# A two-layer hybrid encoder on eight cores: one paced list for the moves of x and h, the head norm in six stages, q and k by token quarter, constants between pieces of x, and the first units of one half ahead

### What is the reference?

```python
for l in range(DEPTH):
    x = x + 0.5 * swiglu(rms_norm(x, ffn1_norm[l]), w_gate1[l], w_up1[l], w_down1[l])
    h = rms_norm(x, mix_norm[l])
    qa, ka, va, qm, km, vm, om, gm, gmerge = split(h @ w_in[l])
    # A: 8 query heads of 64, 2 key heads, +-128 tokens, QK-norm, rotary, sink
    y_a = windowed_gqa_with_sink(rope(norm(qa)), rope(norm(ka)), va, sink[l])
    # B: 4 heads of 128, conv + silu on q and k, forward and backward mLSTM by chunks of 128
    hb = mlstm(qm, km, vm, gates) + flip(mlstm(flip(qm), ...))
    mu = mean(hb); var = mean(square(hb - mu))           # the head norm, over the 128 of a head
    y_m = sigmoid(om) * ((hb - mu) * rsqrt(var + eps) * norm_g)
    g_a, g_m = split(sigmoid(gmerge))
    x = x + (g_a * (y_a @ w_a[l]) + g_m * (y_m @ w_m[l])) @ w_out[l]
    x = x + 0.5 * swiglu(rms_norm(x, ffn2_norm[l]), w_gate2[l], w_up2[l], w_down2[l])
    x = rms_norm(x, block_out_norm[l])
```

### Which lines change?

Loads and stores of x and of h (`load_x`, `read_x`, `save_x`, `save_h`, `store_gen`) go into a list `dq`, in pieces of two or four of their eight blocks; one piece is issued after every second dense unit (after each when more than 14 wait), and `dq_need` issues what is left up to a tag where its data or its room is wanted. The head norm of the mLSTM, which was four functions over five steps, is six stages and the transpose over eight steps, with a sum buffer of its own (`hsum`) and its last stages carried into the next head's convolution. The attention's q and k are loaded by four quarters of the tokens, and a score matmul waits for two of the quarters. At the start the constants are issued between the pieces of x, the weights wait for x, and the first half's eight first FFN units run before the second half's. The credit of p2 and some of its step costs change, and the ring of scratch tiles goes from 8 to 7.

```diff
+        dq = []
+        def dq_step():
+            if dq:
+                dq.pop(0)[1]()
+        def dq_need(tag):
+            while any(t == tag for (t, _) in dq):
+                dq_step()
...
-        NT = 8
+        NT = 7
...
-                c.dma("pool", f"w{sl}", wslot[sl][:, 0:n], src, writes=[wslotB[sl]])
+                c.dma("pool", f"w{sl}", wslot[sl][:, 0:n], src, reads=wdep.get(q, ()), writes=[wslotB[sl]])
...
         def save_h(V, s, t5, src, srcB):
             z = SC[s]
-            c.dma("sp", f"sh{t5}", z.h[t5], src, reads=srcB, writes=[z.hB[t5]])
+            def mk(q):
+                def f():
+                    c.dma("sp", f"sh{t5}_{q}", z.h[t5][:, 4 * q:4 * q + 4], src[:, 4 * q:4 * q + 4], reads=srcB[4 * q:4 * q + 4],
+                          writes=[z.hB[t5][q]])
+                return f
+            for q in range(2):
+                dq_add(("sh", s, t5), mk(q))
...
                 if t == 1:
                     need(gm_)
+                    dq_need(("sx", s, 3))
+                    dq_need(("sh", s, 1))
                     start_prologue(nxt)
...
+        def first_loads(V, s):
+            for k, _ in enumerate(load_x(V, s, 0, now=True)):
+                if k < 3:
+                    load_consts((0, 1, 2)[k])
+            for _ in load_x(V, s, 1, now=True):
+                pass
+            wdep[0] = V.xb(0)
+            for k in range(1, 6):
+                wdep[k] = V.xb(1)
...
+                units = [(jj, sub) for jj in range(HJ) for sub in range(2)]
+                if head is not None and half == 0:
+                    units = [(jj, sub) for sub in range(2) for jj in range(4)] + units[8:]
+                    ahead[0] = NW - 4
...
+                        if ui == 2:
+                            head()
...
-            c.dma("sp", "p2k", kr, z.qr[4], reads=z.qrB[4], writes=[krB])
-            for i in range(4):
-                c.dma("sp", f"p2q{i}", qr[:, i], z.qr[i], reads=z.qrB[i], writes=[qrB[i]])
+            for t5 in range(4):
+                tk = slice(t5 * 512, (t5 + 1) * 512)
+                c.dma("sp", f"p2q{t5}", qk[:, :, tk], z.qr[:, :, tk].rearrange("i p t -> p i t"), reads=[z.qrB[b][t5] for b in range(5)],
+                      writes=[qrB[t5]])
...
                 def epi_b(gi):
-                    g = GO[gi]
-                    h4 = cacc[0].rearrange("p (c e) -> p c e", c=4)
-                    c.tt("dve", cacc[0], cacc[0], cacc[1], ALU.add, reads=[caB[1]], writes=[caB[0]])
-                    c.red(sml[:, 2, 0:4], h4, ALU.add, reads=[caB[0]], writes=[smB])
+                    c.tt("dve", hsum, cacc[0], cacc[1], ALU.add, reads=caB, writes=[hsB])
+                    c.red(sml[:, 2, 0:4], h4, ALU.add, reads=[hsB], writes=[smB])
+                def epi_sq(gi):
                     for k in range(4):
-                        c.act(hn[:, k * 128:(k + 1) * 128], h4[:, k], AF.Square, accum_out=sml[:, 3, k:k + 1], reads=[caB[0]],
-                              writes=[hnB, smB])
+                        c.act(junk, h4[:, k], AF.Square, accum_out=sml[:, 3, k:k + 1], reads=[hsB], writes=[jkB, smB])
...
+                stages = {4: epi_a, 5: epi_b, 6: epi_sq, 7: epi_c1, 8: epi_c2, 9: epi_id, 11: epi_d}
...
-                for st in range(26):
+                for st in range(21):
                     gi, k = st // 5, st % 5
...
-                    if k == 0 and gi > 1:
-                        epi_d(gi - 2)
-                    if 0 < gi < 5:
-                        if k == 0:
-                            epi_b(gi - 1)
-                        elif k == 1:
-                            epi_c(gi - 1)
-                    if k == 4 and gi < 4:
-                        epi_a(gi)
+                    for q in range(3, -1, -1):
+                        if st - 5 * q in stages:
+                            stages[st - 5 * q](q)
...
+                post = []
+                for st in range(21, 27):
+                    todo = [(stages[st - 5 * q], q) for q in range(3, -1, -1) if st - 5 * q in stages]
+                    post.append(lambda todo=todo: [f_(q_) for f_, q_ in todo])
...
-            rate = P2_STEPS / (0.92 * pass_cost(i) - 20.0)
+            rate = P2_STEPS / (0.92 * pass_cost(i) - 41.0)
             credit = 0.0
-            for cost in dense(p):
+            for ui, cost in enumerate(dense(p)):
                 bg_step()
+                if ui % 2 or len(dq) > 14:
+                    dq_step()
```

More of the change, by code:

```diff
@@ L480, in build @@
         z.h = dsc(f"h_s{s}", [4, 128, 8, 512], BF16)
-        z.hB = [Buf(f"dh{s}_{t}") for t in range(4)]
+        z.hB = [[Buf(f"dh{s}_{t}_{q}") for q in range(2)] for t in range(4)]
         z.u = dsc(f"u_s{s}", [8, 128, S], BF16)
@@ L522, in build, with load_consts @@
         psP = Rot([(psum[i], psB[i]) for i in (4, 5, 6)])
[L524 to L528, removed]
+        def load_consts(k):
+            key, dst, src = (("cst0", cb, cb_d), ("cst1", par, par_d), ("cst2", cf, cf_d))[k]
+            cstB.writers.append(c.dma("sp", key, dst[:], src[:, :], writes=[Buf(key)]))
         xT = c.sb("xT", [128, 4 * 4096], F32)
@@ L561, in build @@
         rsR = Ring([rsS[:, i * 512:(i + 1) * 512] for i in range(3)], "rstd")
-        P2W = 49700 // 4
+        P2W = 51776 // 4
         p2s = c.sb("p2s", [128, P2W], F32)
@@ L654, in build @@
         wissued = [0]
-        AHEAD = NW - 2
+        ahead = [NW - 2]
+        wdep = {}
         def wget(name):
@@ L686, in need, with dq_add @@
                 bg_step()
+        dq = []
+        def dq_add(tag, f):
+            dq.append((tag, f))
+        def dq_step():
[4 more added lines that the diff above has]
+                dq_step()
         def evac_rr():
@@ L781, in norm_pe, with load_x, delayed @@
             yield
-        def load_x(V, s, t5, parts=1):
-            w = 8 // parts
+        def load_x(V, s, t5, now=False):
             src = x_d[s, t5].rearrange("p (k t) -> p k t", k=8)
-            for q in range(parts):
-                c.dma("sp", f"lx{V.slot(t5)}_{q}", V.x(t5)[:, q * w:(q + 1) * w], src[:, q * w:(q + 1) * w],
-                      writes=V.xb(t5)[q * w:(q + 1) * w])
+            def mk(q):
+                def f():
+                    c.dma("sp", f"lx{V.slot(t5)}_{q}", V.x(t5)[:, 2 * q:2 * q + 2], src[:, 2 * q:2 * q + 2],
+                          writes=V.xb(t5)[2 * q:2 * q + 2])
+                return f
+            for q in range(4):
+                if now:
+                    yield mk(q)()
+                else:
+                    dq_add(("lx", s, t5), mk(q))
+        def delayed(n, tags, g):
+            for _ in range(n):
+                yield
+            for tag in tags:
+                dq_need(tag)
+            yield from g
         outBs = []
@@ L798, in store_gen @@
         def store_gen(V, s, t5):
-            store_x(V, s, t5)
+            for k0 in range(0, 8, 2):
+                dq_add(("st", s, t5), lambda k0=k0: store_x(V, s, t5, k0, k0 + 2))
             yield
@@ L836, in tables, with ffn_tile @@
                     c.dma("sp", f"cs{k % 2}", z.cs[w][:, tok], d2[:, w * 512:(w + 1) * 512], reads=[dB], writes=[z.csB[w][t5]])
-        def ffn_tile(V, f, l, t, down2, hook=None, last=None, fin=None):
+        def ffn_tile(V, f, l, t, down2, hook=None, last=None, fin=None, head=None):
             alias(actB, [b for b in aregion if b not in actB])
             for half in range(2):
-                for jj in range(HJ):
-                    ws, wB = wget(("gu", f, l, half * HJ + jj))
-                    for sub in range(2):
+                units = [(jj, sub) for jj in range(HJ) for sub in range(2)]
+                if head is not None and half == 0:
+                    units = [(jj, sub) for sub in range(2) for jj in range(4)] + units[8:]
+                    ahead[0] = NW - 4
+                got = {}
+                for ui, (jj, sub) in enumerate(units):
+                    if jj not in got:
+                        got[jj] = wget(("gu", f, l, half * HJ + jj))
+                    ws, wB = got[jj]
+                    if head is not None and half == 0:
+                        if ui == 2:
+                            head()
+                        if ui == 7:
+                            ahead[0] = NW - 2
+                    if True:
                         ss_ = slice(sub * 512, (sub + 1) * 512)
@@ L906, in save_x, with f, read_x, mk @@
             z = SC[s]
-            c.dma("sp", f"sx{V.slot(t5)}_{q}", z.x[t5][:, 2 * q:2 * q + 2], V.x(t5)[:, 2 * q:2 * q + 2], reads=V.xb(t5)[2 * q:2 * q + 2],
-                  writes=[z.xB[t5][q]])
-        def read_x(V, s, t5, q):
-            z = SC[s]
-            c.dma("sp", f"lx{V.slot(t5)}_{q}", V.x(t5)[:, 2 * q:2 * q + 2], z.x[t5][:, 2 * q:2 * q + 2], reads=[z.xB[t5][q]],
-                  writes=V.xb(t5)[2 * q:2 * q + 2])
+            def f():
+                c.dma("sp", f"sx{V.slot(t5)}_{q}", z.x[t5][:, 2 * q:2 * q + 2], V.x(t5)[:, 2 * q:2 * q + 2],
```

(177 more changed lines are left out.)

25 lines of the change are left out of this document (11 added, 14 removed).

### Where does the old version spend its time?

How to read it: one execution, slowest core, us unless ns; L and a number is a source line. 1 busy time by engine, 2 the same in 40 slices (tenths; PEclk the granted TensorE clock), 3 DMA queues, 4 the chain that set the end, 5 groups by cost and what they waited for, 6 DMA issues and landing times.

```text
span 5989.6 us, 91519 instructions; the slowest of 8 cores (5964.7 to 5989.6 us)
## 1 busy us (share of the span) xinstructions
PE 5614.4 (94%) x28266; PEld 2613.6 (44%) x28832; DVE 2810.3 (47%) x5247; ACT 2154.8 (36%) x4078; POOL 1561.4 (26%) x2136
## 2 busy tenths in 40 slices
PE   6999898977999999999999999999999899999999
PEld 2444343433444444444444444444444444444444
DVE  2524436555445445444444454453545656455232
ACT  2123543435343244333443242442444433223221
POOL 1012303433112243332211233432312333222110
PEclk9999999998999999999999999999999999999999
DMA  5647645455556454456746444554855544576455
GB/s 125 131 78 162 159 69 97 82 122 144 112 113 117 71 90 78 87 108 132 193 98 127 76 84 76 90 109 71 216 118 112 104 79 85 107 170 123 74 92 114
DMA packets 327691, 657.91 MB, mean 110 GB/s; under 512 B 111792, under 2 KB 180016, under 8 KB 321072
## 3 DMA queue, kind: packets, MB, share of 16 engines
q0 software_dynamic: 124992, 398.38, 41.4%
q1 hardware_dynamic: 202224, 253.63, 13.7%
HBM read 925.98 MB, written 124.26 MB: 175 GB/s over the span
## 4 chain that ended last, share of the span: by engine, by line
PE 80%; DVE 6%; DMA 4%; ACT 4%; issue 4%; POOL 1%; SPq 1%; DVEq 0%; ACTq 0%; POOLq 0%
PE ps L194 79%; ACT p2s L208 3%; DMA u_s<-xT 2%; DVE p2s L214 2%; DVE p2s L211 1%; POOL p2s L211 1%; ACT tring L208 1%; SPq L132 1%; DMA p2s<-qr_s 1%; PE ps L198 1%; DMA cf_s<-cf 1%; DVE xT L214 0%; DVE actS L211 0%; DMA p2s<-u_s 0%; ACT L208 0%
## 5 line engine op out<-in xcount | busy, mean ns | idle before, releaser
L194 PE MATMUL ps<-hH,wring 128*128 128x512 bf16 x14312 | 3302.1, 384 | 64.7 <-ACT tring L208 22.6
L194 PEld LDWEIGHTS ps<-hH,wring 128*128 128x128 bf16 x14656 | 1425.8, 99 | 1717.6 <-issue 133.1
L194 PE MATMUL ps<-actS,wring 128*128 128x512 bf16 x7304 | 1672.1, 381 | 25.2 <-DVE actS L211 15.5
L208 ACT ACTIVATE tring<-ps 128x512 f32<-128x512 f32 (+1 forms) x1104 | 653.6, 594 | 1765.8 <-PE ps L194 1667.8
L211 DVE TENSOR_TENSOR actS<-ps,tring 128x512 bf16<-128x512 f32 x685 | 472.7, 691 | 1354.5 <-PE ps L194 967.7
L194 PEld LDWEIGHTS ps<-actS,wring 128*128 128x128 bf16 x7488 | 722.9, 98 | 844.4 <-issue 39.6
L214 DVE SCALAR_TENSOR_TENSOR xT<-ps,xT 128x512 f32<-128x512 f32 x640 | 440.9, 690 | 550.9 <-PE ps L194 539.8
L211 POOL TENSOR_TENSOR nacc<-nacc,nsq 128x512 f32<-128x512 f32 x360 | 430.4, 1196 | 695.4 <-ACT nsq L208 684.2
L211 POOL TENSOR_TENSOR p2s<-p2s 128x520 bf16<-128x520 bf16 (+2 forms) x256 | 314.4, 1231 | 923.0 <-DVE p2s L234 452.4
L208 ACT ACTIVATE p2s<-p2s 128x128 bf16<-128x128 f32 (+1 forms) x672 | 300.8, 448 | 669.5 <-DVE p2s L214 425.7
L214 DVE SCALAR_TENSOR_TENSOR tring<-tring,ps 128x512 f32<-128x512 f32 x275 | 189.0, 688 | 421.4 <-PE ps L194 327.5
(11 more groups left out here) (79 smaller groups left out, 3105.2 us busy)
## 6 DMA issues: line engine op xcount, KB each, us to landing
wring<-wgu POOLq DMA_DIRECT2D x352, 512.0 KB, 5.8
wring<-wd POOLq DMA_DIRECT2D x264, 352.0 KB, 4.7
x_s<-xT SPq DMA_DIRECT2D x64, 512.0 KB, 7.8
xT<-x_s SPq DMA_DIRECT2D x64, 512.0 KB, 16.0
wring<-wga POOLq DMA_DIRECT2D x64, 384.0 KB, 4.9
wring<-wgm POOLq DMA_DIRECT2D x64, 384.0 KB, 5.6
wring<-wo POOLq DMA_DIRECT2D x48, 512.0 KB, 6.6
wring<-wu POOLq DMA_DIRECT2D x32, 512.0 KB, 9.3
```

The source lines that it names most:

```text
L194: return self.op("pe", lambda e: e.matmul(out, lhsT, rhs, start=start, stop=stop), reads=reads, writes=writes, inc=inc)
L208: return self.op("act", lambda e: e.activation(out=out, in_=in_, func=func, **kw), reads=reads, writes=writes)
```

### How long did it take before?

| | before |
|---|---|
| time, median of 3 runs | 5999.13 us (5993.56 to 6959.18) |
| time of the profiled execution | 5991.27 us |
| its span, slowest core | 5989.6 us (cores 5964.7 to 5989.6) |
| PE (TensorE matmul) busy | 5614.4 us, 94% |
| DVE busy | 2810.3 us, 47% |
| ACT busy | 2154.8 us, 36% |
| POOL busy | 1561.4 us, 26% |
| mean granted TensorE clock, slowest core | 0.977 |
| bytes moved by DMA | 657.91 MB, mean 110 GB/s |

### What was predicted before the run?

TensorE was taken to bound the kernel, 5614.4 of 5989.6 us. Terms of 75, 22, 10, 20 and 15 us sum to 142 (5857 us); less about a fifth, some 114 us, giving 5885 us, range 5815 to 5965.

### Did it help?

New time over old: 0.9639, so faster.

The change makes the kernel faster: 0.9639 of the time before, 95% interval 0.9611 to 0.9667. That is 5779.53 and 5779.75 us against 5993.56 to 5999.13 us, some 216 us, where 114 us were forecast. In the profiled execution of after the second die's cores had a lower granted clock, so all rows of after are those of core 1 on the first die, and where runs are compared by dies the number is the median span of a die whose cores all had the higher clock: 5978 us before, 5764 us after.

What follows compares the result with a forecast made beforehand.

Steps and rivals of the forecast that it cites:

- the head norm: Transposes ending the mLSTM head norm wait 95.0 us for ScalarE, 24 times; spread over eight steps, 75 us should be won.
- the start: First matmul waits until 38.03 us for constants, FFN begins at 52.65; it should begin near 30, winning 22 us.
- the copies into the staging tiles: Copies into u's staging tiles hold TensorE 31.3 us; paced moves keep the SyncE queue free and win 20 us.
- q and k: Attention loads by quarters should take perhaps 10 of the 12.8 us that TensorE waits.
- the clock: Each gap lowers TensorE's clock, 0.75 in the stretch with the longest; fewer gaps should return about 15 us.
- waits that would follow: p2 shares ScalarE and VectorE with dense units, so next waits show; about a fifth off 142 us, leaving some 114.
- The strongest way to the other side: Paced list falls behind, x pieces issued in bursts, waits of six passes grow over 20 us each: 6140 us.

### Why was the prediction right or wrong?

**Direction and start: right, and the norm was rightly named as the largest part. Size: wrong, 114 us forecast, 216 measured.** The measured time, 5780 us, lies below the forecast range of 5815 to 5965.

The prediction added up four waits of TensorE (75 us for the head norm, 22 for the start, 20 for the copies into the staging tiles, 10 for q and k), added 15 for the clock and took 28 off for waits that would follow. The waits are idle time and the clock is busy time, so the measured parts are split in the same way (in us, means of cores 0, 1 and 3, the cores of the first die whose traces hold all 28832 matmuls):

| | idle time | matmul busy time | both |
|---|---|---|---|
| won by the whole change | 164 | 52 | 215 |
| won by the new norm alone, on the kernel before | 99 | 33 | 132 |
| lost with the old norm put back in the changed kernel | 92 | 33 | 125 |
| lost without the pacing | 64 | 10 | 74 |
| lost with the old start | 28 | 1 | 29 |

So three things make up the 101 us between forecast and measurement: idle time, 127 us counted and 164 won; the clock, 15 and 52; and the 28 taken off, which were not due.

**The main cause is the head norm of the mLSTM.** With its new form alone the old kernel took 0.9783 of its time (130 us); with its old form put back the changed kernel lost 126 us of the 216. The prediction counted 75 us, from the row in which the transposes wait 95 us for ScalarE; measured are 92 to 99 us of idle time, and 33 of clock beside them. The step that failed is the pricing of the norm by the one wait that names it. It failed in two ways, which in part cancel, so that it is luck that 75 is not further off. First, the row does not hold the norm alone. The transposes of k in the convolution have the same line and the same tile name; by their place behind each head's loads, about 53 us of the 96 us on core 5 belong to a head's last group (the last four of its sixteen chunks), while the longest single wait, 15.0 us, is one of k. It hangs on a load of u that was late:

```profile
1318.00 0.81 ACT L208 ACTIVATE p2s<-p2s,par_s 128x512 f32<-128x512 bf16 x1 [14.31 <-DMA p2s<-u_s]
...
1321.59 0.59 PE L198 MATMUL ps<-cb_s,p2s 128*128 128x128 bf16 x4 [15.00 <-ACT p2s L208]
```

Second, and larger: the norm's price lay in rows that the prediction gave to nobody. Its steps stood so close in each queue that every engine waited for the one before. This is one head's end before the change, on core 1, in the timeline of all engines:

```profile
1033.50 2.22 DVE L211 TENSOR_TENSOR p2s<-p2s 128x512 f32<-128x512 f32 x1 [0.47 <-POOL p2s L1488]
...
1036.66 0.31 ACT L208 ACTIVATE p2s<-p2s 128x128 bf16<-128x128 f32 x1 [4.46 <-DVE p2s L231]
...
1039.77 1.04 POOL L211 TENSOR_TENSOR p2s<-p2s 128x4 f32<-128x4 f32 x1 [4.61 <-DVE p2s L219]
...
1042.11 2.25 ACT L208 ACTIVATE p2s<-p2s 128x128 bf16<-128x128 f32 x4 [3.57 <-DVE p2s L214]
1044.27 0.58 ACT L208 ACTIVATE tring<-ps 128x512 f32<-128x512 f32 x1
1044.51 0.59 PE L198 MATMUL ps<-cb_s,p2s 128*128 128x128 bf16 x4 [11.37 <-ACT p2s L208]
```

The sum, the squares, the power and the scaling run one after another, 11 us in all, and TensorE stands before the transposes for 11.37 us. ScalarE waits 4.46 and 3.57 us inside the chain, and the dense unit's activation (`tring`) comes only after it, at 1044.27; the PSUM bank that it reads stays taken till then. The Trainium skill, PSUM — Partial Sum Buffer, section "Engine vs sequencer instructions", says that the queues of ScalarE, VectorE and GpSimd are strict FIFO; the trace agrees: that activation runs only behind the four scalings, although TensorE's last matmul before it had ended at 1033.13 us.

Over the whole run ScalarE was idle for 376 us ahead of the norm's instructions before the change, 96 us with the new norm alone, and 98 us after the whole change. On core 1 of before TensorE waited:

```profile
PE ps L198 <- ACT p2s L208: 97.1, 24, 15.9
...
PE ps L194 <- ACT tring L208: 36.1, 22, 4.3
...
PE ps L194 <- ACT p2s L226: 15.9, 10, 3.7
...
PE ps L194 <- DVE actS L211: 15.5, 10, 3.3
```

With the new norm alone the last three, for the gates' activations, for p2's copies and for VectorE's products, fell to 19.8, 0.5 and 3.4 us. Taking the new norm apart on the old kernel confirms it: six stages without the carry into the next head left the transposes' wait at 92.6 us and still won about 77 us; the carry alone cut that wait by 30 us and won about 29. Both together won 135 (the last three by the median spans of a die's cores, 5978 us before), though a head then also takes 21 steps and not 24, which was not tried alone. So the wait that carries the norm's name was not its price.

**Paced moves: 20 us counted; the row that was named fell by 22, and 57 to 70 us are lost without the pacing.** The wait for ScalarE's copies into the staging tiles fell from 31.3 to 9.1 us on core 1, as counted. Without the pacing, all else changed, the kernel took 5836 us at the least, and TensorE waited 58 us behind ScalarE's and VectorE's staging copies against 11 in the changed kernel, and 17.6 for q and k. The 58 us also exceed the 35 of the kernel before, so part of this loss is the price of more pieces issued at once, and is no gain over the kernel before.

**Start: 22 us counted, 22 to 29 measured.** With the old start put back the kernel took 5801 to 5805 us, 22 above the changed kernel by the median spans of a die's cores and 29 by the three cores of the table.

**Quarters of q and k: 10 us counted, not tried alone.** The wait for q and k fell from 15.7 us to none on core 1, but one of 14.1 us for v followed it in the same stage, so little of the 10 can have been won there; this is argued and not shown. The new credit of p2 was not tried alone either. By the median spans of a die's cores the whole change won 214 us, the new norm alone 135, and the start 22, which leaves 57 for the pacing, the quarters and the credit together; how they share it stays open.

**The clock: 15 us counted, 47 measured on core 1.** The same 28832 matmuls on core 1 were busy for 5633.3 us before and 5586.3 after, and the granted clock rose from 0.979 to 0.990; in the stretch from 600 to 1600 us it rose from 0.93 to 0.96. With the norm alone the busy time fell by 32 us. The prediction had only one row for the clock, a stretch of 25 us around one long wait (not the longest, which is the 38 us at the start); two thirds of what came back came with the norm.

**The deduction of a fifth for waits that would follow was not due.** Waits did follow, 14 us each for v, for the first weights and for a late load of u, but they are already in the 153 us of idle time that core 1 won; the terms were too small as they stood. The strongest way to the other side, a paced list that falls behind, was not seen: TensorE waits 13.2 us in all for the loads of y, which are wanted right after the list is emptied, and waited 11.6 before.

### What carries over to other kernels?

The wait that names an instruction is not what that instruction's chain costs: when a short chain hops between engines, look at each engine's idle time in front of it, for the work queued behind pays there and under other names. Spread such a chain over several steps so that each hop is done before its reader comes up, and do it at the end of a loop too, where the last round otherwise has no steps left to stand in (here 77 us without that, 135 with it). Before a row is priced, see whether it mixes two users of one helper and one tile.

### What did the runs show of the hardware?

The clock gave back much more than expected: on core 1, 153 us less idle time came with 47 us less busy time for the same matmuls, so 0.3 us for each us of gap closed. That is no fixed rate: by the means of three cores the old norm cost 33 us of busy time beside 92 of idle time, and the old start, which is one gap, 1 beside 28. The lower level shows in the timeline as well, in groups of eight matmuls of 128x512. The first eight after a long wait took 3.57 us (the old start), eight in the midst of steady work took 1.89 us in the kernel before, near the ratio of 1.2 to 2.4 GHz.

On GpSimd the power of four values per partition took 1.04 us, and the chain of VectorE, GpSimd, VectorE and ScalarE around it, from the first small VectorE instruction to the last scaling, about 5.7 us (1038.65 to 1044.36 on core 1), for a few values per partition. And a small load can land late though SyncE issues it in good time: in the changed kernel a piece of u was issued at 1227.00 us, ahead of the saves of x that SyncE then held for 23 us, and it landed 21.8 us later, where the two pieces before it took 7.3 us (median). The core's DMA engines were busy for 0.99 of the time from 1231 to 1247 us; that other transfers slowed this one is likely and not shown. The convolution on ScalarE waited 13.33 us for that piece, and TensorE stood for 14.5 us behind it. The issues of 1215 to 1262 us (KB each, median us to landing) and the timeline:

```profile
p2s<-u_s SPq DMA_DIRECT2D x2, 128.5 KB, 7.3
p2s<-u_s SPq DMA_DIRECT2D x1, 128.2 KB, 21.8
```

```profile
1227.00 0.60 SPq L132 DMA_DIRECT2D p2s<-u_s  x1
...
1231.90 23.03 SPq L132 DMA_DIRECT2D x_s<-xT  x3
...
1248.89 0.81 ACT L208 ACTIVATE p2s<-p2s,par_s 128x512 f32<-128x512 bf16 x1 [13.33 <-DMA p2s<-u_s]
```
